# Joined stage of a hybrid decoder layer: silu from tanh with its product on GpSimd, gates' tile first, four inverse batches, longer distances in the plan

## The chip, the cores and the metric

The kernel runs on all 8 cores of one Trainium2 chip. Each core computes 256 of the 2048 output positions and recomputes for itself what these need of the earlier ones; no core exchanges data with another. The metric is the device time in microseconds of the slowest core; lower is better.

## The reference

One decoder layer over 2064 rows (16 meta tokens in front) of width 1024. After a pre-norm one projection gives q, k, v, gates a and b, and z for a gated DeltaNet group of four heads, and q, k, v for eight stick-breaking heads. Then come an output projection and a convolutional gated feed-forward part. The change touches the DeltaNet group:

```python
qkv = silu(causal_dwconv([q, k, v], conv_w))            # 4 taps
beta = sigmoid(b); g = -exp(A_log) * softplus(a + dt_bias)
A = tril(kb k^T * decay, -1);  T = (I + A)^-1           # per chunk of 64 positions
u = T (v*beta);  w = T (k*beta*exp(G))
v_new = u - w S;  o = q_dec S + qk v_new;  S = S*g_last + k_dec^T v_new   # serial over chunks
o = rmsnorm(o, norm_w) * silu(z)
```

## The kernel before

`project_and_delta` is the first of three stages run one after the other (`stick_breaking` and `out_and_ffn` follow). It does the projection and the whole DeltaNet group in one stage, so that matmuls of the projection can fill the waits of the recurrence.

The 2064 rows are 17 tiles (one of 16 rows and 16 of 128), in six blocks. For each block nine output tiles of 128 columns are computed: k0 to k3, ab (the gates), v0 to v3. Behind the last block come twelve short tiles (q, z, sb_q; the last 264 rows only). A product of a k or v tile is 24 matmuls: 8 contraction tiles times three hi/lo passes; ab takes 16. It goes to one of three PSUM ring banks (`ring`, L1204). ScalarE evacuates it twice (L742 into `out` times the last tap, L744 into `stage`) and so frees the bank; VectorE adds three taps (L955, CV); ScalarE applies SiLU (L809, SIL); SyncE stores the tile to HBM, from where F1 and the chunk loads (FL, LC) read it.

Gates: A1, A2, A3 turn the ab rows into decay and beta (exponentials and a logarithm on ScalarE). F1 (per 128-row chunk) makes k^T k times the decay, with a chain over ScalarE (L844), VectorE and GpSimd (`m_w`, `b_col`, `m_low`); MS stores its 32 x 32 blocks. A batch of chunks is loaded (LB) with one block a partition, inverted on VectorE column by column (U: one multiply L943 and one subtract L947 for each of 31 columns), transposed (L1091) and stored (SI). LX loads the inverse back, T1 to T5 build the chunk's factors, and the recurrence takes 34 steps: KS (TensorE L1328, then r on VectorE L1103), SP (TensorE L1340, then state on VectorE L1114, with `state_e` made by GpSimd, L679). For the last six steps V, O, D and OT make the output (FO: its qk and decayed q).

The order of everything is one list, `schedule()`. `main` holds the products, each in `SHARES` = 2 equal parts ("shares", twelve matmuls each); one share is one tick. Each other piece is added with what it needs and a distance in ticks, and is placed at the first tick at which all have been placed that long ago. Every engine walks that list in order and does its part of each event, so a piece whose input is late holds up all behind it on that engine. `BLOCKS`, `BATCHES`, `GROUPS_OF` (columns of the inverse in each tick) and the distances are constants in the text.

## Time and profile before

| | us |
|---|---|
| median of 3 runs | 1239.59 |
| lowest, highest | 1237.3, 1249.07 |
| the profiled execution | 1244.62 |
| its span, core 0 (slowest) | 1242.8 |
| spans of the other cores | 1209.7 to 1237.1 |
| busy in the span: TensorE, VectorE, ScalarE, GpSimd | 1040.8, 702.8, 579.0, 323.0 |
| mean granted clock, of full speed | 0.909 |

Busy times are of the whole span. PE is TensorE, DVE VectorE, ACT ScalarE, POOL GpSimd, SP SyncE. The granted clock is 1.00 at 2.4 GHz and 0.5 at 1.2 GHz. The joined stage covers the first 612 us.

### The profile page before, as it was taken

To read this page: it belongs to the slowest core of one execution; us is meant where nothing else is said; L and a number is where in the kernel's file an instruction comes from. 1 tells how busy PE (TensorE), PEld (TensorE's weight loads), DVE (VectorE), ACT (ScalarE), POOL (GpSimd) and SP (SyncE) were. 2 spreads that over 40 slices of the span, in tenths; PEclk is the share of its full clock that TensorE was granted. 3 is DMA by queue.
4 is the path that set the end of the run, shared out by engine and by line. 5 is a ranking of instruction groups with operands and counts; after the bars stand their busy time and mean duration, and the time that the engine had idled before them with its cause. 6 is when DMAs were issued, how large, how long until landed. Compare 5 with 4: busy or idle time off the path is not lost. (4 is left out here: it accounts for less than half of the span.)

```text
span 1242.8 us, 20572 instructions; the slowest of 8 cores (1209.7 to 1242.8 us)
## 1 busy us (share of the span) xinstructions
PE 1040.8 (84%) x7725; PEld 913.2 (73%) x7725; DVE 702.8 (57%) x1269; ACT 579.0 (47%) x1139; POOL 323.0 (26%) x500
## 2 busy tenths in 40 slices
PE   4898776878888878578567999999998388999996
PEld 4897665767867767556256878787776387999995
DVE  3444486368768589463224444444546248999742
ACT  4556545576475574245122232222322367666642
POOL 1232313124233152022203232222233003444300
PEclk9869897898989899788669999999999599999998
DMA  8354635435445433321176030310000372566551
GB/s 237 96 153 93 159 98 155 99 102 152 102 126 133 119 82 90 75 67 24 32 212 204 1 102 6 98 57 17 1 1 2 118 244 84 175 185 184 188 171 34
DMA packets 113186, 132.80 MB, mean 107 GB/s; under 512 B 34784, under 2 KB 96368, under 8 KB 113088
## 3 DMA queue, kind: packets, MB, share of 16 engines
q1 hardware_dynamic: 113088, 131.49, 37.5%
q8 instruction: 62, 1.02, 0.4%
q14 instruction: 36, 0.29, 0.1%
HBM read 100.11 MB, written 31.35 MB: 106 GB/s over the span
## 5 line engine op out<-in xcount | busy, mean ns | idle before, releaser
L1204 PE MATMUL g_ring<-g_u,g_kept 128*128 128x388 f32 (+3 forms) x864 | 161.8, 347 | 3.5 <-DVE g_kept L1005 3.2
L1204 PE MATMUL g_ring<-g_u,g_left 128*128 128x388 f32 (+3 forms) x672 | 146.3, 377 | 12.2 <-ACT g_stage L744 7.1
L1204 PEld LDWEIGHTS g_ring<-g_u,g_kept 128*128 128x128 f32 x864 | 149.0, 215 | 7.7 <-issue 5.6
L1204 PEld LDWEIGHTS g_ring<-g_u,g_left 128*128 128x128 f32 x672 | 131.0, 223 | 15.8 <-ACT g_stage L744 7.4
L1636 POOL TENSOR_TENSOR s_a_row<-s_a_row,s_c_row 128x768 f32<-128x768 f32 (+5 forms) x53 | 73.7, 1390 | 187.3 <-DVE s_c_row L1741 187.3
L2126 DVE TENSOR_TENSOR f_w_lo<-f_w_raw,f_w_hi 128x1024 fp32r<-128x1024 f32 (+1 forms) x76 | 96.6, 1271 | 43.5 <-ACT f_w_hi L2051 43.3
L955 DVE SCALAR_TENSOR_TENSOR g_out<-g_stage,g_conv_w,g_out 128x384 f32<-128x384 f32 (+1 forms) x144 | 88.8, 616 | 53.9 <-ACT g_stage L744 50.0
L1842 PE MATMUL s_acc<-s_w_hi,s_u 128*128 128x512 f32 x272 | 93.5, 414 | 20.8 <-DMA s_u<-u_d 18.3
L2187 PE MATMUL f_b_acc<-f_u_lo,f_w_hi 128*128 128x258 f32 x352 | 100.2, 285 | 0.0
L2187 PE MATMUL f_b_acc<-f_u_hi,f_w_hi 128*128 128x258 f32 x352 | 100.0, 284 | 0.0
L2187 PE MATMUL f_b_acc<-f_u_hi,f_w_lo 128*128 128x258 f32 x352 | 99.6, 283 | 0.0
L1842 PE MATMUL s_acc<-s_u,s_w_hi 128*128 128x384 f32 (+2 forms) x384 | 92.2, 327 | 0.0
L2051 ACT CAST f_w_hi<-f_w_raw 128x1024 fp32r<-128x1024 f32 (+1 forms) x76 | 77.4, 1020 | 28.1 <-PE f_b_acc L2187 23.4
L1842 PEld LDWEIGHTS s_acc<-s_w_hi,s_u 128*128 128x128 f32 x272 | 53.6, 197 | 36.2 <-DMA s_u<-u_d 18.5
L1741 DVE TENSOR_TENSOR_SCAN s_c_row<-s_c_row,s_floor 128x385 f32<-128x385 f32 (+2 forms) x84 | 72.0, 896 | 13.8 <-POOL s_c_row L1623 12.7
L1761 DVE COPY s_a_t<-s_turned 128x768 f32<-128x768 f32 (+2 forms) x40 | 35.1, 877 | 75.9 <-PE s_turned L1879 75.8
L943 DVE TENSOR_TENSOR g_outer<-g_blk,g_inv 48x87 f32<-48x87 f32 (+21 forms) x155 | 59.4, 383 | 23.7 <-DMA g_blk<-m_blocks 20.2
L1842 PEld LDWEIGHTS s_acc<-s_u,s_w_hi 128*128 128x128 f32 x384 | 66.3, 191 | 3.5 <-issue 3.2
L2187 PEld LDWEIGHTS f_b_acc<-f_u_hi,f_w_lo 128*128 128x128 f32 x352 | 66.8, 190 | 0.0
L2187 PEld LDWEIGHTS f_b_acc<-f_u_hi,f_w_hi 128*128 128x128 f32 x352 | 66.7, 190 | 0.0
L2187 PEld LDWEIGHTS f_b_acc<-f_u_lo,f_w_hi 128*128 128x128 f32 x352 | 66.6, 189 | 0.0
L947 DVE TENSOR_TENSOR g_inv<-g_inv,g_outer 48x87 f32<-48x87 f32 (+21 forms) x155 | 61.4, 396 | 5.3
(266 smaller groups left out, 2296.5 us busy)
## 6 DMA issues: line engine op xcount, KB each, us to landing
f_w_raw<-w_units SPq DMA_DIRECT2D x68, 512.0 KB, 4.6
u_d<-g_u SPq DMA_DIRECT2D x10, 1536.0 KB, 11.3
s_u<-u_d SPq DMA_DIRECT2D x8, 1536.0 KB, 13.8
g_x_in_t<-h SPq DMA_DIRECT2D x16, 512.0 KB, 5.0
g_region<-proj SPq DMA_DIRECT2D x32, 256.0 KB, 3.8
proj<-g_out SPq DMA_DIRECT2D x40, 192.0 KB, 2.2
g_x_in_t<-w_in SPq DMA_DIRECT2D x12, 512.0 KB, 3.6
g_region<-w_in SPq DMA_DIRECT2D x9, 512.0 KB, 7.5
```

The source lines that it names most:

```text
L943: nc.vector.tensor_tensor(part, m[:, j, j + 1:].unsqueeze(2).to_broadcast([n, below, cols]), t[:, j, 0:cols].unsqueeze(1).to_broadcast([n, ...
L947: nc.vector.tensor_tensor(t[:, j + 1:, 0:cols], t[:, j + 1:, 0:cols], part, ALU.subtract)\
L955: nc.vector.scalar_tensor_tensor(out=to, in0=src[:, HX - k:HX - k + wid], scalar=w[:, TAPS - k:TAPS - k + 1], in1=to, op0=ALU.mult, op1=AL ...
L1204: last = nc.tensor.matmul(to, weights(tile, wt)[:, k], u[:, p, b % 2, k, cols], start=(j == 0), stop=(j == len(parts) - 1))
L1636: nc.gpsimd.tensor_tensor(a_row[0:n, r, 0:heads, 0:w], a_row[0:n, r, 0:heads, 0:w], c_row[0:n, r, 0:heads, 1:w + 1], ALU.mult).then_inc(at ...
L1741: last = nc.vector.tensor_tensor_scan(out=line, data0=line, data1=limit[:, ::-1], initial=1.0, op0=ALU.mult, op1=ALU.max)
L1761: nc.vector.tensor_copy(dst, src).then_inc(ev_ok, 1)
L1842: last = nc.tensor.matmul(to, left[lt], right[rt], start=(k == 0 and x == 0), stop=(k == KT - 1 and x == 2))
L2051: nc.scalar.copy(w_hi[:, un % SPLIT, 0:n], w_raw[:, un % RAW, 0:n]).then_inc(wh_ok, 1)
L2126: nc.vector.tensor_tensor(w_lo[:, un % SPLIT, 0:n], w_raw[:, un % RAW, 0:n], w_hi[:, un % SPLIT, 0:n].bitcast(F32), ALU.subtract).then_inc ...
L2187: last = nc.tensor.matmul(result(r)[:, 0:n], w[:, s, k], right(k, v), start=(first and i == 0), stop=(final and i == len(parts) - 1))
```

## The change

- Silu: x·sigmoid(x) is computed as h·(1 + tanh h) with h = x/2. The taps are halved once (GpSimd, event C2), ScalarE writes tanh into the staging slot, GpSimd adds 1 and multiplies (two instructions a tile). The same holds for q and z. For z ScalarE evacuates twice. Evacuation of tile n waits for the product of tile n-2 instead of its taps.
- The ab tile is the first of each block instead of the fifth.
- Blocks (0,3), (3,6), (6,9), (9,11), (11,14), (14,17); three shares of eight matmuls instead of two of twelve; four inverse batches (6, 5, 3, 3 chunks) instead of five, with two columns a tick (four in the last).
- Distances of two or three ticks between the gates' pieces, in F1, between T1 to T5 and between the recurrence's KS and SP (shorter for later steps: `EASY`, `HARD`). The taps are one tick behind their product instead of none.
- `same` is dropped: its use of VectorE goes to `decay`.

```diff
-LONG_TILES = [("k", i) for i in range(GH)] + [("ab", 0)] + [("v", i) for i in range(GH)]
+LONG_TILES = [("ab", 0)] + [("k", i) for i in range(GH)] + [("v", i) for i in range(GH)]
-    BLOCKS = [(0, 2), (2, 5), (5, 8), (8, 11), (11, 14), (14, NT)]
+    BLOCKS = [(0, 3), (3, 6), (6, 9), (9, 11), (11, 14), (14, NT)]
-    SHARES = 2
+    SHARES = 3
-    BATCHES = [(0, 5), (5, 8), (8, 11), (11, 14), (14, NC)]
+    BATCHES = [(0, 6), (6, 11), (11, 14), (14, NC)]
-    GROUPS_OF = [4, 2, 2, 2, 4]
+    GROUPS_OF = [2, 2, 2, 4]
-    KR, VR, ER, VS, ML, OS = 4, 2, 2, 4, 7, 3
+    KR, VR, ER, VS, ML, OS = 4, 2, 2, 4, 8, 3
+    EASY, HARD = 13, 23
-        main = [("XL", 0), ("XL", 1), ("C",), ("WL", 0), ("WL", 1), ("WL", 2), ("WL", 3), ("X1", 0), ("X1", 1),
-                ("X2", 0), ("XL", 2), ("X2", 1), ("XL", 3), ("H", 0), ("H", 1), ("C2",), ("WS", 0), ("WS", 1)]
+        main = [("XL", 0), ("XL", 1), ("C",), ("WL", 0), ("X1", 0), ("WL", 1), ("X1", 1), ("WL", 2), ("X2", 0), ("XL", 2),
+                ("C2",), ("WL", 3), ("X2", 1), ("XL", 3), ("H", 0), ("X1", 2), ("WS", 0), ("X2", 2), ("XL", 4), ("WS", 1),
+                ("H", 1)]
-            at = {4: 0, 9: 1, 13: 2}
+            at = {6: 0, 13: 1, 20: 2}
...
-            chain = [(("SP", s - 1), 1)] if s > 1 else []
-            add(("KS", s), (("T4", c), 1), *chain)
+            slow = 2 if s < EASY else 1
+            chain = [(("SP", s - 1), slow)] if s > 1 else []
+            add(("KS", s), (("T4", c), 2 if s < HARD else 1), *chain)
...
-                add(("SP", s), (("KS", s), 1), (("T5", c), 1), *held)
+                add(("SP", s), (("KS", s), 2 if s < HARD else 1), (("T5", c), 2 if s < HARD else 1), *held)
...
-                    add(("CV", b, i), (("P", b, i, SHARES - 1), 0))
+                    add(("CV", b, i), (("P", b, i, SHARES - 1), 1))
...
-            add(("T4", c), (("T1", c), 1), *slots)
-            add(("T3", c), (("T2", c), 1))
-            add(("T5", c), (("T4", c), 1), (("T3", c), 1), *([(("SP", 2 * c - 2), 0)] if c >= 2 else []))
+            add(("T4", c), (("T1", c), lag), *slots)
+            add(("T3", c), (("T2", c), lag))
+            add(("T5", c), (("T4", c), lag), (("T3", c), lag), *([(("SP", 2 * c - 2), 0)] if c >= 2 else []))
...
-            add(("A2", b), (("A1", b), 1))
-            add(("A3", b), (("A2", b), 2))
+            add(("A2", b), (("A1", b), 2))
+            add(("A3", b), (("A2", b), 3))
...
-                add(("F1", c), (("TR", c), 1), (("FL", c), 4), (("A3", b), 1), *([(("F1", c - 1), 2)] if c else []),
+                add(("F1", c), (("TR", c), 2), (("FL", c), 4), (("A3", b), 2), *([(("F1", c - 1), 2)] if c else []),
...
+            def swish(to, from_, n):
+
+                pool.wait_ge(tanh_ok, n + 1)
+                nc.gpsimd.tensor_scalar(from_, from_, 1.0, None, ALU.add).then_inc(raised_ok, 1)
+                pool.wait_ge(raised_ok, n + 1)
+                nc.gpsimd.tensor_tensor(to, from_, to, ALU.mult).then_inc(silu_ok, 1)
+
...
+                if kind == "SIL":
+                    n, w = conv_at[a], width(a[0])
+                    swish(out[:, n % OS, 0:w], stage[:, n % 2, 0:w], n)
...
+                elif kind == "C2":
+                    pool.wait_ge(tables_in, TABLES)
+                    nc.gpsimd.tensor_scalar(conv_w[:], conv_w[:], 0.5, None, ALU.mult).then_inc(taps_ok, 1)
...
                 if n >= 2:
-                    act.wait_ge(conv_ok, n - 1)
+                    act.wait_ge(silu_ok, n - 1)
...
-                    nc.scalar.activation(out[:, n % OS, 0:w], out[:, n % OS, 0:w], ACT.Silu).then_inc(silu_ok, 1)
+                    nc.scalar.activation(stage[:, n % 2, 0:w], out[:, n % OS, 0:w], ACT.Tanh).then_inc(tanh_ok, 1)
```

## Rows read from the trace of the kernel before

**Rows 1.** First line of the page.

```profile
span 1242.8 us, 20572 instructions; the slowest of 8 cores (1209.7 to 1242.8 us)
```

**Rows 2.** Stretches of the joined stage: busy us (instructions) of each engine, then clock, DMA.

```profile
17.00:133.00 116.00, 102.67 (x574) 98.77 (x575) 54.93 (x104) 67.38 (x133) 27.08 (x46) 0.87 0.51 138
133.00:445.00 312.00, 250.67 (x1944) 223.61 (x1942) 203.27 (x450) 179.44 (x383) 89.29 (x147) 0.89 0.46 120
445.00:537.00 92.00, 67.68 (x675) 59.44 (x674) 71.42 (x153) 42.05 (x103) 23.34 (x28) 0.91 0.31 84
537.00:612.00 75.00, 60.13 (x550) 39.88 (x550) 31.67 (x85) 30.46 (x108) 19.01 (x28) 0.81 0.13 29
```

**Rows 3.** Timeline, product shares of twelve matmuls: start, us, engine, line.

```profile
94.57 2.38 PE L1204 MATMUL g_ring<-g_u,g_kept 128*128 128x388 f32 x12
...
516.32 1.72 PE L1204 MATMUL g_ring<-g_u,g_kept 128*128 128x264 f32 x12
...
526.48 2.99 PE L1204 MATMUL g_ring<-g_u,g_kept 128*128 128x264 f32 x12
```

**Rows 4.** TensorE's waits, 17 to 537 us: total us, times, longest.

```profile
PE g_b_r L1328 <- DVE g_state L1114: 22.3, 12, 6.6
PE g_b_m L1299 <- DMA g_x<-inverse: 15.6, 3, 8.1
PE g_b_s L1340 <- DVE g_r L1103: 8.1, 9, 1.8
...
PE g_ring L1204 <- ACT g_stage L744: 7.5, 5, 3.2
```

**Rows 5.** Timeline of TensorE: last product share, first and tenth KS behind it.

```profile
534.94 1.72 PE L1204 MATMUL g_ring<-g_u,g_kept 128*128 128x264 f32 x12
...
540.95 0.66 PE L1328 MATMUL g_b_r<-g_state,g_region 128*64 128x128 f32 x8 [1.66 <-DVE g_state L1114]
...
601.20 1.11 PE L1328 MATMUL g_b_r<-g_state,g_region 128*64 128x128 f32 x4
```

**Rows 6.** Groups by line, ScalarE: busy us, mean ns, idle before.

```profile
L809 ACT ACT_TABLE_LOAD x29 | 37.2, 1283 | 0.5
...
L844 ACT ACT_TABLE_LOAD x17 | 21.8, 1283 | 0.3
```

**Rows 7.** Groups by line and shape, GpSimd.

```profile
L679 POOL TENSOR_TENSOR g_state_e<-g_state,g_e_last 128x512 f32<-128x512 f32 x33 | 37.1, 1125 | 95.4 <-DVE g_state L1114 95.4
...
L668 POOL TENSOR_TENSOR g_m_w<-g_m_w,g_b_col 128x256 f32<-128x256 f32 x17 | 13.3, 782 | 1.3
...
L674 POOL COPY g_m_low<-g_m_w 128x128 f32<-128x128 f32 x17 | 6.7, 397 | 0.0
```

**Rows 8.** Timeline, a GpSimd multiply and VectorE instructions beside and behind it.

```profile
487.76 2.01 POOL L687 TENSOR_TENSOR g_q_sq<-g_q 128x1056 f32<-128x1056 f32 x1
487.99 1.90 DVE L943 TENSOR_TENSOR g_outer<-g_blk,g_inv 48x112 f32<-48x112 f32 x1
489.93 0.27 DVE L947 TENSOR_TENSOR g_inv<-g_inv,g_outer 48x112 f32<-48x112 f32 x1
```

**Rows 9.** Timeline of the start.

```profile
17.32 10.49 PE L1204 MATMUL g_ring<-g_u,g_kept 128*128 128x148 f32 x48 [3.16 <-DVE g_kept L1005]
...
24.41 0.38 ACT L742 ACTIVATE g_out<-g_ring,g_conv_w 128x144 f32<-128x144 f32 x1 [6.80 <-DMA g_norm_w<-gdn_norm_w]
...
30.43 1.28 DVE L964 SCALAR_TENSOR_TENSOR g_x_in_t<-g_x_in_t,g_rstd_x,g_w_row 128x1024 f32<-128x1024 f32 x1 [0.81 <-POOL g_rstd_x L634]
...
33.77 1.52 DVE L972 TENSOR_TENSOR g_u<-g_ring,g_u 128x512 fp32r<-128x512 f32 x2
```

**Rows 10.** Groups by line, VectorE (the taps by shape).

```profile
L955 DVE SCALAR_TENSOR_TENSOR g_out<-g_stage,g_conv_w,g_out 128x384 f32<-128x384 f32 x120 | 79.9, 666 | 37.8 <-ACT g_stage L744 34.6 <-DVE g_u L972 0.3
...
L947 DVE TENSOR_TENSOR g_inv<-g_inv,g_outer 48x87 f32<-48x87 f32 (+21 forms) x155 | 61.4, 396 | 5.3
L943 DVE TENSOR_TENSOR g_outer<-g_blk,g_inv 48x87 f32<-48x87 f32 (+21 forms) x155 | 59.4, 383 | 23.7 <-DMA g_blk<-m_blocks 20.2
```

More of the change, by code:

```diff
@@ L209, in schedule @@
                 add(("ST", n), (("Q", n, SHARES - 1), 1))
-        for t in range(2, NT):
-            if t > 3:
+        for t in range(3, NT):
+            if t > 4:
                 add(("XL", t), (("X2", t - 2), 0))
@@ L327, in project_and_delta @@
         m_w, g_tri = m_.sb("m_w", [P, 2, GH, H]), m_.sb("g_tri", [P, 2, GH, H])
-        decay, same = m_.sb("decay", [P, GH, H]), m_.sb("same", [P, GH, H])
+        decay = m_.sb("decay", [P, GH, H])
         m_low = m_.sb("m_low", [P, ML, GH, S])
@@ L378, in project_and_delta @@
         ring_free = m_.sems("ring_free", RING)
-        tap_ok, conv_ok, silu_ok, convq_ok, siluq_ok, qs_stored = (
-            m_.sem(n) for n in "tap_ok conv_ok silu_ok convq_ok siluq_ok qs_stored".split())
+        tap_ok, taps_ok, conv_ok, tanh_ok, raised_ok, silu_ok, convq_ok, qs_stored = (
+            m_.sem(n) for n in "tap_ok taps_ok conv_ok tanh_ok raised_ok silu_ok convq_ok qs_stored".split())
         ab_ps, ain_ok, aneg_ok, aexp_ok, one_ok, ln_ok, soft_ok, g_ok, beta_ok, rate_ok = (
@@ L623, in triangle @@
                 nc.gpsimd.tensor_tensor(g_tri[:, n % 2], heads(half_tri), at(c, g, H), ALU.mult).then_inc(gtri_ok, 1)
+            def swish(to, from_, n):
[3 more added lines that the diff above has]
+                nc.gpsimd.tensor_tensor(to, from_, to, ALU.mult).then_inc(silu_ok, 1)
             for ev in EVENTS:
                 kind, a = ev[0], ev[1:]
-                if kind == "X1":
+                if kind == "SIL":
+                    n, w = conv_at[a], width(a[0])
+                    swish(out[:, n % OS, 0:w], stage[:, n % 2, 0:w], n)
+                elif kind == "SILQ":
+                    n, = a
+                    swish(q[:, SHORT_TILES[n][1]], stage[:, n % 2, 0:QW], len(CONVS) + n)
+                elif kind == "Q" and a[1] == SHARES - 1 and SHORT_TILES[a[0]][0] == "z":
+                    n = a[0]
+                    pool.wait_ge(evac_ok, NBK * NL + n + 1)
+                    swish(z[:, SHORT_TILES[n][1]], stage[:, n % 2, 0:QW], len(CONVS) + n)
+                elif kind == "X1":
                     t, = a
@@ L757, in evacuate_short @@
                     nc.scalar.copy(stage[:, n % 2, 0:HX + QW], src[:, 0:HX + QW]).then_inc(free, 1)
-                elif kind == "sb_q":
+                elif kind == "z":
+                    nc.scalar.activation(stage[:, n % 2, 0:QW], src[:, 0:QW], ACT.Tanh, scale=0.5).then_inc(tanh_ok, 1)
+                    nc.scalar.activation(z[:, i], src[:, 0:QW], ACT.Copy, scale=0.5).then_inc(evac_ok, 1)
+                    act.wait_ge(evac_ok, NBK * NL + n + 1)
+                    act.sem_inc(free, 1)
+                else:
                     for s in range(OS):
@@ L812, in _ @@
                     act.wait_ge(convq_ok, n + 1)
-                    nc.scalar.activation(q[:, SHORT_TILES[n][1]], q[:, SHORT_TILES[n][1]], ACT.Silu).then_inc(siluq_ok, 1)
+                    nc.scalar.activation(stage[:, n % 2, 0:QW], q[:, SHORT_TILES[n][1]], ACT.Tanh).then_inc(tanh_ok, 1)
                 elif kind == "A2":
@@ L1079, in _ @@
                         dve.wait_ge(ksq_ok, c)
-                    nc.vector.tensor_tensor(same[:], m_w[:, c % 2], heads(half_eye), ALU.mult).then_inc(eye_ok, 1)
+                    nc.vector.tensor_tensor(decay[:], m_w[:, c % 2], heads(half_eye), ALU.mult).then_inc(eye_ok, 1)
                     dve.wait_ge(eye_ok, c + 1)
-                    nc.vector.tensor_reduce(k_sq[:, c % 2], same[:], AX_X, ALU.add).then_inc(ksq_ok, 1)
+                    nc.vector.tensor_reduce(k_sq[:, c % 2], decay[:], AX_X, ALU.add).then_inc(ksq_ok, 1)
                 elif kind == "U":
```

36 lines of the change are left out of this document (15 added, 21 removed).

## The prediction, made before the changed kernel was run

> **What bounds the kernel now.** I read the page first. The profiled span is 1242.8 us [rows 1]. The joined stage ends at about 612 us and the other two stages take the remaining 631. Nothing in the diff reaches those two, so I leave them at 631 us and work on the first 612.
>
> The stretches of that stage come next [rows 2]. From the first product to the end (17 to 612 us, 595 us) TensorE is busy 481.1 us and idle 113.9: 13.3 us in 17 to 133, 61.3 in 133 to 445, 24.3 in 445 to 537 and 14.9 in the tail. VectorE is busy 361 us, ScalarE 319 and GpSimd 159 of these 595. No engine is full; TensorE, which takes its instructions in order, comes closest and waits for results of the others. The granted clock costs it more: (1 - clock) times each stretch is 15 + 34 + 8 + 14 = 72 us. Twelve product matmuls of 264 columns take 1.72 us at 2.4 GHz and 2.99 us at 1.2 GHz [rows 3]; the slow ones come right after the longest wait for the state, 6.6 us [rows 4]. Waiting is paid twice, once as idle time and once as slow clock behind it.
>
> The waits of TensorE between 17 and 537 us say for whom it waits [rows 4]: 22.3 us for the new state, 8.1 for r (both are the recurrence: KS needs the state of SP, SP needs r of KS), 15.6 for the inverse to come back from HBM, 7.5 for ScalarE to free a ring bank. Each of these is an instruction put in TensorE's order too close behind what it needs. The events stand one product share apart, and a share of twelve 384-column matmuls lasts 2.38 us [rows 3]; in that time the other engines must do evacuation, three taps, SiLU and a recurrence step.
>
> Last, the tail. The last product share ends at 534.94 + 1.72 = 536.7 us. Behind it stand ten passes of L1328, from the 25th recurrence step on, the first at 540.95 and the last at 601.20: 60.25 / 9 = 6.7 us apart; only 11 us of pure ending remain after the tenth starts [rows 5]. So 75 us of the stage run with no product to fill the waits.
>
> **The change part by part.** The sum is made against this profiled execution, 1244.6 us by its own time (span 1242.8); the median of the three runs shown is 1239.6, so I take 5 us off at the end for that.
>
> *Table loads.* There are 29 loads before a SiLU and 17 before the decay exponential of F1 at 1283 ns each [rows 6]; the loads around the logarithm come on top and stay. Functions alternate and each alternation costs a load. With tanh in the place of SiLU, about 54 loads go if tanh lies in the table that exp needs: 54 x 1.283 = 69 us of ScalarE. ScalarE is busy 319 of 595 us, so this isn't worth 69 us; it is worth the part somebody waits for, 7.5 us of bank waits and part of what is late behind F1. I count it inside the body term below. The Trainium skill, ScalarE: Activation LUTs, section on table sets, puts exp and tanh in one set and prices a switch at about 2.66 us; by that price 144 us of ScalarE would go. The trace has 1.283 us a load, with 0.5 us idle over 29 of them.
>
> *The product on GpSimd.* Each of 48 k/v tiles, 4 q and 4 z tiles gets a one-input add and a two-input multiply on GpSimd. The trace has no such shape. Two-input rows are 782 ns for 256 columns [rows 7] and 2.01 us for 1056 [rows 8], so 384 columns lie near 0.97 us; the one-input copy of 128 columns takes 397 ns [rows 7], and I take 0.5 us for 384 columns (bounds 0.4 and 0.97, the copy and the two-input row). 32 wide tiles x 1.47 + 24 narrow ones (256 to 272 columns) x 1.2 = 76 us (bounds 65 and 100). GpSimd rises from 159 to 235 us, still under half. It does not compete for TensorE's time, but it has two effects. First, the multiply and VectorE exclude each other: the 2.01 us multiply of q_sq runs at 487.76, and the 112-element VectorE multiply that starts at 487.99 takes 1.90 us, the subtract of the same size behind it 0.27 [rows 8]. The multiplies are 32 x 0.97 + 24 x 0.78 = 50 us; VectorE is busy 361 of 595 us and most of that is two-input work, so I expect 0.6 x 50 = 30 us more on VectorE (bounds 0 and 50). The Trainium skill says it in GPSIMD Engine Reference, Key points: the SBUF interfaces are shared with VectorE, with contention against VectorE instructions that read two SBUF inputs. By that rule every overlap counts, which is the upper bound of 50 us, and it speaks against this part of the change; the trace agrees in the one pair shown. Second, a staging slot is free only after this multiply, so ScalarE's evacuation of tile n waits for the GpSimd work of tile n-2 where it waited for the taps. Queued behind it on ScalarE are the bank release and with it the next product. The new plan puts tap event, SiLU event and next use 1, 2 and 6 shares behind the product; two tiles are over 9 us, so I cost it at nothing, and the cover is GpSimd's lag being under two tiles. GpSimd also multiplies the taps by 0.5 once, in front of the statistics of tile 2.
>
> *Start.* Block 0 needs three tiles of x where it needed two. The first product starts at 17.32 us, and ScalarE waits 6.8 us for the tables, until 24.41 [rows 9]. Now GpSimd waits for the tables in front of the normalisation of tile 2. The tables are issued some 3 us earlier and behind less weight traffic, so I take 21 us. In the kernel before, tile 2 is scaled from 30.43 us on and its split ends at 33.77 + 1.52, 4.9 us later [rows 9]: the first product starts at 26, 9 us later than now. Block 0 is 276 columns instead of 148; at the low clock of this phase that is (249 - 218) ns x 192 = 6 us more (249 ns from 2.99/12, 218 from 10.49/48). Block 3 is 260 instead of 388 wide: 192 x (2.38 - 1.72)/12 = -10.6. Start term: 9 + 6 - 10.6 = about **+5**.
>
> *Inverse batches.* Four instead of five batches of 31 columns; a column is one multiply and one subtract, 383 + 396 ns [rows 10]. One batch is 25 us of VectorE with its transposing copy, which pays for the 30 us above. But two columns now stand in each share of eight matmuls, where they stood in each share of twelve. A tile of 384 columns is then six columns = 4.7 us, plus taps 2.0 (3 x 666 ns), plus about 3.3 of splitting, scaling, step and F1 work = 10 us of VectorE, against 2 x 2.38 = 4.8 us of product and about 2.6 of other TensorE work (F1, T1 to T5 and two steps of a chunk, an estimate) = 7.4. In a batch (16 shares, 5.3 tiles) VectorE falls behind by 2.6 x 5.3 = 14 us, and the longer distances absorb some 5. The first batch is thinner than before (4 columns in each share) and the last equals before, so two batches x about 8 = 16 us of new TensorE waits.
>
> *Gates first, longer distances.* With ab as tile 0, its chain (A1, A2, A3) is done before the keys of the block are there, so F1, MS and the batch are due some four tiles earlier in the block. Working through the due times, a stage of 198 shares gets its last inverse stored at about share 176; steps below 13 are four shares apart, those to 23 three, the others two; step 12 falls at about 139, step 22 at 169, step 30 at 188, step 34 at 195. All ten steps of today's tail then lie in front of the last product share, save perhaps one. A product wait for state or r has two shares (3 us and what stands between) where it had one. Of the 98.9 us of idle time before 537 I take away two thirds of the recurrence's (20 of 30.4), ten of the inverse's 15.6, and 20 of the rest (keys, banks, the A and F1 chains that waited for ScalarE): 50. Less the 16 of the inverse density: body term **-34**. Distances cost nothing themselves as long as the steps end in time; if not, each late step returns 6 us.
>
> *Tail.* 75.3 us (536.7 to 612) shrink to the pure ending, 11 us, and one late step, 15 in all. TensorE was busy 60.1 us in the tail at a clock of 0.81; of it about 45 us at 2.4 GHz move in front of the last product. 75 - 15 - 45: **-15**.
>
> *Clock.* 72 us are lost to it. The idle time in the body falls from 99 to 65 us and the tail with its 0.81 mostly goes, but start and inverse batches keep theirs. I take a fifth beside the part in the tail term: **-15** (bounds 0 and -35).
>
> Sum: 5 - 34 - 15 - 15 = -59, from which I take back 9 for the 30 us of VectorE slowed by GpSimd, about a third of which falls where VectorE is last: -50. 1244.6 - 50 = 1194.6, and 5 off for this execution's place over the median: **1190 us**.
>
> **Rivals.**
> 1. *VectorE becomes the bound* (12%). GpSimd's 50 us of multiplies fall into the batches, where VectorE already needs 10 us against 7.4. Then all 16 shares of each of the four batches run at VectorE's pace: 30 us instead of 9 and 16 become 30. 1190 + 35 = 1225. For it: rows 8; against: VectorE is busy only 203 of 312 us in the middle.
> 2. *The other side: GpSimd gates the banks* (9%). GpSimd takes its queue in order. If it stands in F1's chain (waiting for k_sq, 17 times) or for a state when tanh of the next tile is ready, the evacuation two tiles on waits, three ring banks fill, and TensorE stops and falls to 1.2 GHz. It decides from the point where GpSimd's lag passes two tiles, 15 us. At 4 us for one tile in two, 24 x 4 = 96 us, with the sum's -50 this ends at 1190 + 96 = 1286. Against it: GpSimd is idle 95 us for the state alone [rows 7], waits that the plan puts behind what they need.
> 3. *The steps don't end before the products* (10%). The gain of the distances is given back by spacing: five or six steps of 6 us stay in the tail, 1190 + 33 = 1223.
> 4. *The loads don't go* (4%): tanh sits in another table than exp. ScalarE keeps 69 us, the body term loses 15: 1205.
> 5. *Nearly all waits go* (10%): body idle under 30 us and the clock with it, 1190 - 35 - 15 = 1140 to 1170.
>
> **How the numbers follow.** The forecast itself (1172 to 1208) has 55%, the rivals the rest. I take 1% (12 us, so 1227 and 1252) as about what a measurement of this kernel can tell from no change. Rivals 1 and 3 lie just under that bound with half their chance, so faster gets 0.55 + 0.10 + 0.04 + half of 0.22 = 0.80, less 0.02 for unknowns; same 0.12; slower 0.10. The range of 8 in 10 leaves out rival 2 and part of 5 and 3: 1160 to 1234.
>
> **What would show it.** the 29 + 17 loads before SiLU and F1's exponential gone, one beside each logarithm left; first product near 26 us; one or two passes of the KS line behind the last product share instead of ten; TensorE's waits for state and r under 12 us in total; GpSimd near 235 us in the stage; the taps' mean above 666 ns; the stage's end near 562. The prediction fails if bank waits (the product behind the staging copy) exceed 20 us, if the stage's last product isn't followed within 20 us by its end, or if idle time grows in the batches by more than 30 us.

## The result and the profile after

| | before | after |
|---|---|---|
| median | 1242.81 us (8 runs) | 1255.72 us (8 runs, 1251.02 to 1261.75) |
| ratio | | **1.0114**, 95% interval 1.0079 to 1.0149 |
| the profiled execution's own time | 1244.6 us | 1254.27 us |
| first product, last product's end, stage's end | 17.3, 536.7, 611 us | 28.5, 618.4, 624.5 us |

Slower by 1.1%, where 1190 us was forecast: sign and range both missed. Below, ratios are to the kernel before on the same chip, and one point is 0.01 of it, 12.4 us. Some executions of any kernel here run a few per cent longer at a lower clock; the medians count them and the ratios leave them out on both sides, so the ratios are what is compared.

First the page of the kernel after, span and busy time of each engine; it answers to [rows 1].

```profile
span 1252.5 us, 20573 instructions; the slowest of 8 cores (1231.9 to 1252.5 us)
...
PE 1024.0 (82%) x7725; PEld 894.1 (71%) x7725; DVE 692.3 (55%) x1206; ACT 508.7 (41%) x1089; POOL 427.5 (34%) x613
```

The two stages behind the joined one take 628 us (631 before): all of the loss is in the joined stage. Its stretches (columns as in [rows 2]):

```profile
17.00:155.00 138.00, 97.76 (x617) 90.73 (x618) 70.89 (x120) 58.01 (x129) 65.52 (x101) 0.89 0.53 154
155.00:481.00 326.00, 247.19 (x2071) 217.18 (x2070) 204.91 (x442) 135.94 (x372) 147.93 (x199) 0.90 0.38 105
481.00:625.00 144.00, 118.07 (x1054) 93.62 (x1052) 76.02 (x169) 57.69 (x176) 49.38 (x62) 0.84 0.21 57
...
17.00:618.40 601.40, 460.68 (x3726) 400.29 (x3726) 350.44 (x727) 249.97 (x669) 261.93 (x359) 0.88 0.38 106
```

The tail is gone as planned: 6.1 us run behind the last product share, against 75. But the stretch from 17 us to that share's end, which had 99 us of idle TensorE [rows 2], now has 601.4 - 460.7 = 141. TensorE's waits in the stage, which answer to [rows 4]:

```profile
PE g_b_m L1295 <- DMA g_front_k<-proj: 32.3, 4, 14.7
PE g_b_r L1350 <- DVE g_state L1136: 23.8, 14, 3.9
PE g_ring L1226 <- ACT g_stage L767: 19.0, 9, 4.6
PE g_b_s L1362 <- DVE g_r L1125: 13.6, 8, 2.6
...
PE g_b_m L1321 <- DMA g_x<-inverse: 8.9, 5, 6.7
PE g_b_m L1321 <- DVEq L1099: 8.1, 1, 8.1
PE g_ring L1240 <- ACT g_stage L767: 7.3, 2, 3.8
```

State and r together are 37.4 us, and the waits for them were to fall below 12. The keys that F1 multiplies come last from HBM (32.3 us), where the kernel before waited 7.9:

```profile
PE g_b_m L1273 <- DMA g_front_k<-proj: 7.9, 1, 7.9
```

The products' waits for a bank (staging copy, L767) went from 7.5 to 19.0, and the transposes of x (L1240), which use the same ring, wait another 7.3 for that copy. T2, the first matmul that uses the loaded inverse (L1321), waits 8.9 for the load and once 8.1 for VectorE to free its bank (L1099).

ScalarE did get its relief. Groups of table loads, which answer to [rows 6]: only those beside the logarithm are left, and no line of F1's exponential is among them.

```profile
L847 ACT ACT_TABLE_LOAD x6 | 7.7, 1283 | 0.1
L831 ACT ACT_TABLE_LOAD x6 | 7.7, 1283 | 0.1
```

With one more, 13 loads stand in the stage where there were 67. The Trainium skill (ScalarE: Activation LUTs, the section on table sets) puts exp and tanh in one set; that holds here. ScalarE's busy time in the stage fell from 319 to 252 us, and the kernel didn't get faster. GpSimd's two instructions a tile, by shape, and one group of VectorE's taps:

```profile
L632 POOL TENSOR_SCALAR g_stage<-g_stage 128x384 f32<-128x384 f32 x32 | 41.2, 1287 | 75.2 <-ACT g_stage L831 75.2
L634 POOL TENSOR_TENSOR g_out<-g_stage,g_out 128x384 f32<-128x384 f32 x32 | 33.3, 1040 | 2.7
...
L632 POOL TENSOR_SCALAR g_stage<-g_stage 128x272 f32<-128x272 f32 x8 | 7.7, 961 | 13.3 <-ACT g_stage L831 13.3
...
L634 POOL TENSOR_TENSOR g_out<-g_stage,g_out 128x256 f32<-128x256 f32 x8 | 6.4, 800 | 0.7
```

```profile
L977 DVE SCALAR_TENSOR_TENSOR g_out<-g_stage,g_conv_w,g_out 128x384 f32<-128x384 f32 x96 | 66.5, 692 | 5.3 <-ACT g_stage L767 2.2 <-DVE g_u L994 0.5
```

The silu takes 2.33 us of GpSimd for a wide tile and 115 us in the stage, where 1.47 and 76 were forecast. The Trainium skill (GPSIMD Engine Reference, 4.1 Engine selection) calls a one-input operation there roughly line rate and a two-input one about twice VectorE's time. The runs say otherwise of the first: at 384 columns the one-input add takes 1287 ns and the two-input multiply 1040, so the add is the dearer of the two.

### The profile page after: what moved, and what is told of

Read it like the earlier page. It is cut to its first block and busy times, and to the rows that moved or that the text cites. A ratio compares the mean times of both kernels' runs of the same rounds, so it can differ in the third digit from the quotient of the medians.

```text
span 1252.5 us, 20573 instructions; the slowest of 8 cores (1231.9 to 1252.5 us)
## 1 busy us (share of the span) xinstructions
PE 1024.0 (82%) x7725; PEld 894.1 (71%) x7725; DVE 692.3 (55%) x1206; ACT 508.7 (41%) x1089; POOL 427.5 (34%) x613
## 5 line engine op out<-in xcount | busy, mean ns | idle before, releaser
L1226 PE MATMUL g_ring<-g_u,g_left 128*128 128x388 f32 (+2 forms) x720 | 146.7, 357 | 18.6 <-ACT g_stage L767 18.6
L1226 PE MATMUL g_ring<-g_u,g_kept 128*128 128x388 f32 (+7 forms) x816 | 154.0, 340 | 8.2 <-DVE g_u L994 6.2
L1226 PEld LDWEIGHTS g_ring<-g_u,g_left 128*128 128x128 f32 x720 | 128.8, 209 | 25.2 <-ACT g_stage L767 20.8
L1226 PEld LDWEIGHTS g_ring<-g_u,g_kept 128*128 128x128 f32 x816 | 133.8, 209 | 13.7 <-DVE g_u L994 6.4
L632 POOL TENSOR_SCALAR g_stage<-g_stage 128x384 f32<-128x384 f32 (+3 forms) x56 | 63.1, 1127 | 126.1 <-ACT g_stage L831 104.7
L977 DVE SCALAR_TENSOR_TENSOR g_out<-g_stage,g_conv_w,g_out 128x384 f32<-128x384 f32 (+2 forms) x144 | 93.2, 647 | 7.4 <-ACT g_stage L767 2.7
L2073 ACT CAST f_w_hi<-f_w_raw 128x1024 fp32r<-128x1024 f32 (+1 forms) x76 | 77.2, 1017 | 28.1 <-PE f_b_acc L2209 23.5
L1763 DVE TENSOR_TENSOR_SCAN s_c_row<-s_c_row,s_floor 128x385 f32<-128x385 f32 (+2 forms) x84 | 71.9, 895 | 13.7 <-POOL s_c_row L1645 12.6
L831 ACT ACTIVATE g_stage<-g_out 128x384 f32<-128x384 f32 (+2 forms) x48 | 23.5, 490 | 117.9 <-DVE g_out L977 117.8
```

The lines of the kernel that those rows point to most:

```text
L632: nc.gpsimd.tensor_scalar(from_, from_, 1.0, None, ALU.add).then_inc(raised_ok, 1)
L831: nc.scalar.activation(stage[:, n % 2, 0:w], out[:, n % OS, 0:w], ACT.Tanh).then_inc(tanh_ok, 1)
L977: nc.vector.scalar_tensor_tensor(out=to, in0=src[:, HX - k:HX - k + wid], scalar=w[:, TAPS - k:TAPS - k + 1], in1=to, op0=ALU.mult, op1=AL ...
L1226: last = nc.tensor.matmul(to, weights(tile, wt)[:, k], u[:, p, b % 2, k, cols], start=(j == 0), stop=(j == len(parts) - 1))
L1763: last = nc.vector.tensor_tensor_scan(out=line, data0=line, data1=limit[:, ::-1], initial=1.0, op0=ALU.mult, op1=ALU.max)
L2073: nc.scalar.copy(w_hi[:, un % SPLIT, 0:n], w_raw[:, un % RAW, 0:n]).then_inc(wh_ok, 1)
```

## Where the time is lost inside the stage

The four inverse batches (31 columns each) lie at 172 to 216, 311 to 358, 409 to 458 and 500 to 538 us. Stretches of the kernel after:

```profile
172.00:216.00 44.00, 29.47 (x134) 28.17 (x135) 38.57 (x86) 11.39 (x29) 15.09 (x16) 0.73 0.31 90
311.00:358.00 47.00, 35.20 (x220) 30.96 (x219) 43.46 (x99) 18.07 (x50) 17.47 (x16) 0.90 0.22 63
409.00:458.00 49.00, 41.06 (x359) 34.51 (x359) 46.72 (x99) 26.67 (x75) 20.21 (x18) 0.93 0.31 89
500.00:538.00 38.00, 23.06 (x177) 19.07 (x177) 33.81 (x81) 9.61 (x26) 7.78 (x8) 0.67 0.22 70
```

In these 178 us VectorE (third pair) is busy 162.6, or 91%; TensorE is busy 128.8 and the granted clock is 0.67 in the last one. VectorE is the fullest engine of the batches. The kernel before has five of them:

```profile
161.00:198.00 37.00, 23.35 (x130) 21.25 (x128) 33.20 (x86) 16.37 (x33) 6.54 (x7) 0.82 0.23 62
251.00:324.00 73.00, 61.12 (x509) 53.33 (x508) 57.65 (x132) 46.95 (x106) 27.63 (x39) 0.93 0.47 125
339.00:412.00 73.00, 63.36 (x513) 55.00 (x512) 54.73 (x122) 44.98 (x100) 23.71 (x34) 0.91 0.48 128
433.00:493.00 60.00, 48.04 (x494) 41.67 (x493) 52.60 (x111) 37.21 (x83) 23.21 (x34) 0.97 0.30 82
514.00:543.00 29.00, 18.12 (x193) 15.16 (x193) 26.49 (x70) 11.30 (x38) 3.18 (x3) 0.88 0.20 54
```

There VectorE is busy 224.7 of 272 us, 83%, and TensorE idles 58.0 us. In the four batches of after it idles 49.2, which is less in all and more of the stretch (28% against 21%). So the batches are denser, but the idle time that the stage gained isn't in them: over the whole stage it rose from 113.9 to 144.5 us, and outside the batches from 56 to 95. What grew over the stage is the wait for the keys (24 us more), the waits for the staging copy (19 more, with the transposes) and the start, where the first product comes 11 us later.

The timeline of the second batch shows how a busy VectorE reaches TensorE:

```profile
337.55 0.42 DVE L965 TENSOR_TENSOR g_outer<-g_blk,g_inv 80x252 f32<-80x252 f32 x1
...
338.34 1.92 DVE L977 SCALAR_TENSOR_TENSOR g_out<-g_stage,g_conv_w,g_out 128x384 f32<-128x384 f32 x3
...
340.29 0.52 ACT L831 ACTIVATE g_stage<-g_out 128x384 f32<-128x384 f32 x1 [7.00 <-DVE g_out L977]
...
340.72 0.56 ACT L765 ACTIVATE g_out<-g_ring,g_conv_w 128x384 f32<-128x384 f32 x1
...
341.18 0.47 ACT L767 COPY g_stage<-g_ring 128x388 f32<-128x388 f32 x1
...
341.70 2.62 PE L1226 MATMUL g_ring<-g_u,g_left 128*128 128x388 f32 x8 [2.96 <-ACT g_stage L767]
```

The taps stand behind inverse columns on VectorE. ScalarE, in order, stands 7.00 us at tanh for them, and behind tanh are the next tile's evacuation and the staging copy that frees the bank; TensorE stands 2.96 us. ScalarE's waits of this kind total:

```profile
ACT g_stage L831 <- DVE g_out L977: 117.8, 35, 8.7
```

That is 39.0 us in the kernel before and 77.5 in the changed plan with SiLU on ScalarE (`a_silu_act`).

## Experiments: the silu

**a_silu_act**: the changed kernel with SiLU back on ScalarE, on its own output; GpSimd does neither add nor multiply. The main line:

```diff
-   nc.scalar.activation(stage[:, n % 2, 0:w], out[:, n % OS, 0:w], ACT.Tanh).then_inc(tanh_ok, 1)
+   nc.scalar.activation(out[:, n % OS, 0:w], out[:, n % OS, 0:w], ACT.Silu).then_inc(silu_ok, 1)
```

> The changed kernel with SiLU on ScalarE again (in place, one instruction a tile; the halving of the taps becomes a multiply by 1), the new plan kept. Theory G (the silu on GpSimd is what costs: 1.29 + 1.04 us a wide tile in the way of the next evacuation, of the store and of GpSimd's other work): 1255 - 20 = 1235 or below, TensorE's waits for staging and for the keys of F1 fall from 26 and 32 us to about 10 each. Theory P (the plan is what costs; a tick is eight matmuls now, so a distance of four ticks before a load from HBM is used is 6.1 us where it was 9.5): within 8 us of 1255, or slower, as about 46 table loads of 1.28 us come back.

1228.06 us, ratio 0.9866 (0.9827 to 0.9906). The loads are back (29 + 17 and the rest) and the kernel is 2.5 points faster than the changed one. So the silu from tanh on GpSimd costs 31 us in this plan. TensorE waits 22.4 us for the keys where the changed kernel waits 32.3, 9.4 for r (13.6), and 1.5 for VectorE at T2 with none for the inverse's load (17.0 together). The waits for the staging copy don't fall, 15.5 + 12.6 = 28.1 us against 26.3. Theory G had the time, and neither of the two waits that it named came down to 10. Its batches:

```profile
164.00:203.00 39.00, 27.99 (x144) 26.68 (x143) 35.05 (x86) 16.48 (x34) 3.68 (x7) 0.81 0.36 108
293.00:336.00 43.00, 34.43 (x229) 29.85 (x227) 39.78 (x99) 22.54 (x55) 7.89 (x8) 0.96 0.24 68
385.00:430.00 45.00, 38.32 (x351) 32.38 (x352) 42.46 (x101) 28.88 (x76) 9.40 (x8) 0.96 0.38 99
465.00:503.00 38.00, 24.72 (x183) 20.53 (x184) 33.39 (x84) 10.43 (x29) 4.43 (x4) 0.64 0.25 70
```

Four batches in 165 us with 150.7 of VectorE, against 178 with 162.6: with GpSimd's silu beside it the same VectorE work takes 12 us longer, and the batches take 13. Over the whole stage VectorE is busy 330.7 us here and 351.8 in the kernel after. Of these 21 us, 13.9 are in the inverse's multiplies and subtracts (85.4 and 99.3 us) and 3.6 in the taps.

**b_silu_pool**: the kernel before with tanh and the two GpSimd instructions, plan and blocks as they were. The main line:

```diff
-   nc.scalar.activation(out[:, n % OS, 0:w], out[:, n % OS, 0:w], ACT.Silu).then_inc(silu_ok, 1)
+   nc.scalar.activation(stage[:, n % 2, 0:w], out[:, n % OS, 0:w], ACT.Tanh).then_inc(tanh_ok, 1)
```

> The kernel before with only the silu of the change (tanh on ScalarE, addition and product on GpSimd, taps halved once). Theory G: slower than before by 10 us or more, 1253 or above, though some 46 table loads go. Theory P: same as before or faster, 1230 to 1243.

1260.32 us, ratio 1.0101 (1.0057 to 1.0144): about 12 us lost in the old plan too. The add took 1242 ns for 384 columns.

**a_no_add**: the changed kernel without the add and its wait, so the output is tanh times h.

```diff
-                nc.gpsimd.tensor_scalar(from_, from_, 1.0, None, ALU.add).then_inc(raised_ok, 1)
-                pool.wait_ge(raised_ok, n + 1)
```

> The changed kernel without the addition of 1 on GpSimd (left out, so silu is computed as h times tanh h): 56 instructions of 0.86 to 1.29 us less, 63 us of GpSimd, and its latency off each tile. Theory G: about half of what a_silu_act gains, 1255 - 12 = 1243. Theory P: within 5 us of 1255.

1244.68 us, ratio 1.0009 (0.9976 to 1.0043): the add alone is worth 1.05 points, 13 us.

**s_dummy** and **s_dummy_wait**: `a_silu_act` with work on GpSimd that nobody needs, at the places of the silu; the second first waits, as the silu does, for ScalarE's result of that tile. 112 one-input and 144 two-input instructions of 144 columns, each followed by a wait for itself.

```diff
+                        nc.gpsimd.tensor_scalar(spare[:], spare[:], 1.0, None, ALU.mult).then_inc(raised_ok, 1)
...
+                        nc.gpsimd.tensor_tensor(spare[:], spare[:], spare[:], ALU.mult).then_inc(raised_ok, 1)
```

> The same without the wait, so GpSimd never stands in its queue for a tile. What is left is its time and the exclusion with VectorE. If the exclusion costs, as rival 1 of the prediction says: 1228 + 15 or more. If the standing in the queue costs: near 1228, and s_dummy_wait well above it.

> a_silu_act (new plan, SiLU on ScalarE, 1228 us) with work on GpSimd that nobody waits for, at the place where silu's was and behind the same kind of wait (until the tile's SiLU is done): two additions-like and two or three products of 144 columns on a tile of its own, some 2.3 us a wide tile. If the cost of 27 us comes from GpSimd's time, from its queue standing in that wait and from the exclusion with VectorE: 1228 + 18 = 1246 or above. If it comes from the chain (the store, the next evacuation and F1's keys wait for the product): within 8 us of 1228.

```profile
L636 POOL TENSOR_SCALAR g_spare<-g_spare 128x144 f32<-128x144 f32 x112 | 79.7, 712 | 5.4
L638 POOL TENSOR_TENSOR g_spare<-g_spare 128x144 f32<-128x144 f32 x144 | 73.9, 513 | 11.6
```

s_dummy: 0.9981 (0.9953 to 1.0009), 1.15 points above a_silu_act, with VectorE 12.8 us busier in the stage (343.5 against 330.7). Its four batches take 174 us with 158 of VectorE, 91% again. Work on GpSimd whose result nobody needs costs 14 us, through VectorE and through GpSimd's own later pieces, which stand behind it; the two aren't separated. It had 154 us of work where the silu has 115, so this is rather an upper value for that share. s_dummy_wait: 1.001 (0.9976 to 1.0044); its interval overlaps that of s_dummy, so what the place in GpSimd's queue costs (3 or 4 us by the medians' ratio) isn't separated. The rest of the 31 us, some 13, is put down to the chain from tanh to whoever needs silu; that is a remainder of ratios whose intervals are 3 to 5 us wide on either side, not measured by itself. The waits named under a_silu_act speak for the keys' store and not for the staging slot.

**a_product_dve**: the changed kernel, the two GpSimd instructions replaced by one on VectorE.

```diff
+                nc.vector.scalar_tensor_tensor(out=to, in0=from_, scalar=1.0, in1=to, op0=ALU.add, op1=ALU.mult)\
+                  .then_inc(silu_ok, 1)
```

> The changed kernel with silu's addition and product as one instruction on VectorE ((tanh + 1) times h, 0.62 us at 384 columns) right behind tanh, GpSimd free of it. About 46 table loads (59 us of ScalarE) stay away, VectorE gets 56 x 0.58 = 32 us more and stands while tanh runs. If ScalarE's loads matter on the way of a tile: below 1228, near 1220. If VectorE is what TensorE waits for: 1235 to 1245.

1222.66 us, ratio 0.9818 (0.9767 to 0.987): 3.0 points better than the changed kernel. The instruction takes 576 ns at 384 columns. VectorE, busy 351.8 us in the stage with the product on GpSimd, is busy 358.2 with the product on itself: moving it away had saved VectorE 6 us.

**b_product_dve**: the same in the plan of before.

> The kernel before with SiLU as a tanh on ScalarE and its product as one instruction on VectorE; plan and blocks stay. In the changed plan this product took 33 us off the changed kernel and 5 off the same plan with SiLU on ScalarE. Theory 1 (table loads cost little on the path, so their removal is worth about the same in either plan): 3 to 8 us below before, near 1236. Theory 2 (in the old plan the loads sit on the path of the evacuations, 54 of them): 12 us or more below before. Rival (VectorE, now with 54 more instructions of half a microsecond, is nearer the path in the old plan): at or above before.

1233.37 us, ratio 0.9905 (0.9873 to 0.9938): without the loads, and with the product on VectorE, the old plan gains 12 us, as theory 2 had it. This is the gain after the product is paid (27.5 us of VectorE in the changed plan); what the loads alone are worth no run shows.

## Experiments: the plan

**a_far6** and **s_far6**: six shares in place of four between a load from HBM and its use (`FL`, and likewise `LC` and `LX`), in the changed kernel and in `a_silu_act`.

```diff
-                add(("F1", c), (("TR", c), 2), (("FL", c), 4), (("A3", b), 2), *([(("F1", c - 1), 2)] if c else []),
+                add(("F1", c), (("TR", c), 2), (("FL", c), 6), (("A3", b), 2), *([(("F1", c - 1), 2)] if c else []),
```

> The changed kernel with six ticks instead of four between a load from HBM (FL, LC, LX) and its use (F1, T1, T2, TO, FO), which is 9.1 us of products, about what four ticks were before. Theory P: TensorE's 32 us behind the keys of F1 fall under 12 and the time by 15 to 25 us, to about 1235. Theory G: the store is late, not the load's distance: under 8 us gained, and the ends of inverse batches come later.

> a_silu_act with six ticks instead of four before a load from HBM is used. a_far6 gained about 10 us over the changed kernel. If that was the missing time between load and use: a_silu_act shows 22 us of waits for F1's keys, so 1228 - 10 = 1218. If six ticks only helped to hide silu's lateness: within 5 us of 1228.

a_far6: 1.0014 (0.998 to 1.0049), 1.0 point (12 us) better than the changed kernel; the wait for the keys fell from 32.3 to 8.7 us, so half of what TensorE stopped waiting there it lost elsewhere, and the gain lies between the two theories. s_far6: 0.9807 (0.9751 to 0.9863), 0.6 points below a_silu_act with overlapping intervals. Four shares were 4 x 2.38 = 9.5 us of product work before and are 4 x 1.59 = 6.3 now: a distance left alone in the diff had become shorter.

**s_near**: `a_silu_act` with the distances of before, three shares kept (some of the lines):

```diff
-    EASY, HARD = 13, 23
+    EASY, HARD = 0, 0
-            lag = 2 if c < 14 else 1
+            lag = 1
```

> a_silu_act (1228 us) with the distances of before between the recurrence's, F1's and the gates' pieces and taps at once behind their product; shares, blocks, batches and gates' place of the change. By the prediction's working the distances took away 50 us of waits: 1228 + 25 or more. If a distance of two ticks of eight matmuls is hardly more than one of twelve, so that most of the term was an error of mine: within 8 us of 1228.

1.0225 (1.0155 to 1.0294), 3.6 points above a_silu_act. The whole stage on core 3:

```profile
17.00:628.00 611.00, 476.64 (x3738) 415.25 (x3738) 331.95 (x730) 323.69 (x729) 144.25 (x249) 0.87 0.36 104
```

TensorE idles 134 us of it, against 116 in a_silu_act, and is busy 19 us longer at a lower clock (0.87 and 0.91). So with three shares the longer distances bring about 45 us, near the 50 of waits that the prediction gave them.

**b_shares3**: the kernel before with three shares of eight matmuls; the places in a block that are counted in shares move with it (two more lines).

```diff
-    SHARES = 2
+    SHARES = 3
```

> The kernel before with one number changed: each wide tile's products are cut into three shares in place of the before kernel's number, so a step between two pieces of the recurrence is shorter, while the distances, counted in such steps, stay as they were. Theory 1 (the changed plan's shorter steps ate most of what its longer distances bring): 25 to 35 us above the kernel before, ratio 1.02 or more, with the waits for the inverse, the gates' results and the state well above the 15.6, 8.1 and 22.3 us of before. Theory 2 (the number of shares is neutral, the lost gain lies elsewhere): within 8 us of before.

1.0299 (1.0114 to 1.0485): 3 points, 37 us, lost by the shorter share alone; the interval, from two executions, leaves anything from 14 to 60 us. Theory 1 had the size and not the waits. On the slowest core these lead (whole stage):

```profile
PE g_b_m L1308 <- DVEq L1077: 19.1, 2, 10.1
PE g_ring L1204 <- ACTq L733: 18.7, 5, 6.0
PE g_ring L1204 <- DVE g_u L972: 12.8, 1, 12.8
```

They are waits for a bank that VectorE or ScalarE frees late: T3 behind F1's work on VectorE, products behind the evacuation of the gates' tile and behind VectorE's splitting of x. The wait for the state is 9.8 us and that for the keys 8.9, no more than before (22.3 and 7.9). In its five batches TensorE idles 53 us, against 58: here too the loss is outside them.

**s_two**: `a_silu_act` with two shares and the distances of before; order, blocks and four batches stay. Beside the lines of `s_near`:

```diff
-    SHARES = 3
+    SHARES = 2
```

> The changed plan with SiLU on ScalarE, but two shares per wide tile and the distances of before: of the plan only the order of the tiles, the blocks with their opening and the four batches remain. Theory 1 (three shares and the longer distances cancel each other, and what the plan gains comes from the rest): 1222 to 1234 us, like the 1228 us with three shares and the longer distances. Theory 2 (the two together are worth what the prediction gave them, some 40 us less, and the rest of the plan costs time): 1245 us or more.

0.9612 (0.9522 to 0.9703, from two executions), 2.5 points below a_silu_act. Neither theory had this: the pair doesn't cancel and doesn't gain, it costs 31 us. Between s_near and s_two the distances are equal and only the share differs: 6.1 points, twice what b_shares3 shows in the plan of before. Stretches of core 5 of this run, the two middle batches:

```profile
286.00:351.00 65.00, 54.16 (x432) 47.54 (x431) 50.74 (x116) 33.42 (x78) 17.47 (x33) 0.95 0.46 126
371.00:438.00 67.00, 57.45 (x586) 49.33 (x586) 51.79 (x118) 42.44 (x104) 19.82 (x34) 0.95 0.31 82
```

Sixteen shares now last 65 and 67 us and not 43 and 45, VectorE is busy 77 to 78% of them, and TensorE executes 432 and 586 matmuls where it executed 229 and 351. In the batches the share's length sets how many columns VectorE must do per unit of TensorE's work. On this core the last product ends at 501.4 us and the stage at 561.0, so a tail of 60 us is back, and the stage still ends 30 us earlier than in a_silu_act. Waits for state before the last product are 9.7 us (23.3 in a_silu_act's stage).

**a_two**: the changed kernel, GpSimd's silu kept, with the same two shares and distances.

> The changed kernel with its silu on GpSimd kept, but two shares per wide tile and the distances of before. With SiLU on ScalarE the same step took 22 us off (1228 to 1206), since steps, products and their evacuations then stood less in each other's way. If the silu's cost (28 us in the changed plan, 17 in that of before) and the pair's add up, 1256 less 22 gives 1234, a ratio of 0.99. If the silu on GpSimd cost so much because three shares and the longer distances leave it no slack, it costs under 15 us here: 1221 or less. If the step bounds the stage by itself (GpSimd's 263 us of work and VectorE's waits for it), 1245 or more.

0.9811 (0.9727 to 0.9894), 3.0 points below the changed kernel and 2.0 above s_two. The time, 1214.6 us, is in the range of the second theory, but by the ratios the silu costs 25 us here and not under 15, as the pair cost more than the 22 us assumed: the two causes add up within the intervals.

**s_ab5**, **s_blocks**, **s_five**: `a_silu_act` with the gates' tile fifth; with the blocks and opening of before (batches end at 5, 11, 14); with five batches.

```diff
-LONG_TILES = [("ab", 0)] + [("k", i) for i in range(GH)] + [("v", i) for i in range(GH)]
+LONG_TILES = [("k", i) for i in range(GH)] + [("ab", 0)] + [("v", i) for i in range(GH)]
```

```diff
-    BLOCKS = [(0, 3), (3, 6), (6, 9), (9, 11), (11, 14), (14, NT)]
+    BLOCKS = [(0, 2), (2, 5), (5, 8), (8, 11), (11, 14), (14, NT)]
```

```diff
-    BATCHES = [(0, 6), (6, 11), (11, 14), (14, NC)]
+    BATCHES = [(0, 6), (6, 9), (9, 11), (11, 14), (14, NC)]
```

> a_silu_act with the gates' tile fifth in each block again. If its place at the front carries the plan's gain (F1, MS and the inverse some four tiles earlier): 1240 or above. If F1 is held by the keys, which are three or four tiles behind the gates anyway: within 6 us of 1228.

> a_silu_act with the blocks and the opening of before (two tiles of x in block 0, inverse batch 0 of five chunks, batch 1 of six). The start term of the prediction was +5; the trace of the change starts its first product 11 us later and ends block 0 13 us later. If that lag is carried to the end: 1228 - 10 = 1218. If the wider block 0 gives it back (more products stand behind the same weights, block 3 is narrower): 1228 or above.

> The changed plan with SiLU on ScalarE and five batches of the inverse in place of four (steps 0 to 6, 6 to 9, 9 to 11, 11 to 14 and the rest), so one batch more of its small instructions. By the prediction's density term four batches are cheaper than more: expected 3 to 8 us above the 1228 us of this plan with four. If the batch's cost lies in its latency and not in its count, a smaller batch is ready sooner and the time is equal or below 1228.

Gates fifth 0.9889 (0.9848 to 0.993) and five batches 0.9917 (0.9882 to 0.9952): both intervals overlap that of a_silu_act, so differences of 3 and 6 us aren't told from none. Old blocks 0.9976 (0.9943 to 1.001): 1.1 points worse, although the first product starts at 16.2 us and not at 27.6. The changed blocks, opening and batches together pay for the late start.

**p_far6_start** and **p_two_start**: product on VectorE and taps halved behind the third tile's statistics; the first with the changed plan and six shares for loads, the second with two shares and the distances of before.

```diff
+                    if t == 2:
+                        pool.wait_ge(tables_in, TABLES)
+                        nc.gpsimd.tensor_scalar(conv_w[:], conv_w[:], 0.5, None, ALU.mult).then_inc(taps_ok, 1)
```

> All that helped in one: silu's product on VectorE (1222.7 alone), six ticks before a load from HBM is used (4.5 us less with SiLU on ScalarE), and the taps halved behind the statistics of tile 2 and not in front of them (3 us earlier first product). If they add: 1222.7 - 4.5 - 3 = 1215. If TensorE is by now held by the recurrence alone: 1220 to 1224.

> The same two shares and short distances, with the SiLU product as one instruction on VectorE and the taps halved behind the third tile's statistics. By theory 1, 1214 to 1224 us, as the version with three shares, longer distances and six steps for the loads (1216); by theory 2, 1235 us or more.

p_far6_start: 1215.89 us, 0.9784 (0.9726 to 0.9842). p_two_start: **1190.31 us, 0.9564 (0.9506 to 0.9623)**, the fastest of all, 4.4% under before, and below both theories' ranges; its interval overlaps that of s_two. Its span:

```profile
span 1190.3 us, 20517 instructions; the slowest of 8 cores (1171.2 to 1190.3 us)
```

## Why the prediction was wrong, step by step

The forecast put the stage's end near 562 us; it came at 624.5. The sum failed at two of its terms: the silu on GpSimd, taken at 9 us, costs 31 net of the table loads that it saves, and of the body term, taken at -34, nothing came. In points of ratio the 62 us are the silu (2.5) and the pair of shares and distances (2.5 to 3.0): with both taken back (s_two) the ratio is 0.9612, or 1195 us against the 1242.8 of the result. That this is close to the 1190 forecast is chance, as s_two is another kernel.

1. *Table loads*: right. 13 remain of 67, and they weren't priced at their 69 us. b_product_dve puts the gain, product on VectorE paid, at 12 us.
2. *The product on GpSimd*, "I take 0.5 us for 384 columns": wrong, and its upper bound of 0.97 too. The copy in [rows 7] takes 397 ns for 128 columns; carried over by width it gives 1.19 us, and 1.287 was measured. I treated a row of 128 columns as if nearly all of it were fixed cost. 115 us in the place of 76, GpSimd 263 in the stage and not 235.
3. *Exclusion*: the size was near (VectorE 21 us longer, 30 said), the weight was wrong. "About a third" of it, where VectorE is last, took back 9 us. In the batches 12 us more of VectorE stand beside 13 us more of time, and in s_dummy 12.8 us of VectorE beside 14. That the one makes the other is read from these sums and from VectorE's 91% in each, not tested apart from GpSimd's own lateness.
4. *"I cost it at nothing"*, the wait of the evacuation for the product two tiles on: nearly right. ScalarE waits only 2.2 us for GpSimd's product in front of an evacuation, and TensorE's waits for the staging copy are 26.3 us, 28.1 with SiLU on ScalarE. What did grow is ScalarE's wait at tanh for the taps, 117.8 us against 77.5, and behind it TensorE's waits for the keys, r and T2. The price missing from the sum is that of silu's lateness for the store and F1, which the step didn't name.
5. *Inverse batches*: the density came, the added waits of 16 us didn't. VectorE is at 91% over the four batches (83% in the five of before), also without GpSimd's part (150.7 of 165 us in a_silu_act). But in a middle batch, 5.3 tiles, it works 43.5 and 46.7 us, 8.2 and 8.8 a tile and not 10, and TensorE idles 49.2 us in all four, against 58.0 before. The sign of failure that the prediction set, idle time in the batches growing by more than 30 us, did not appear. Of rival 1 (12%) the condition is there and the price isn't: the lost time lies outside the batches.
6. *Longer distances*, "has two shares (3 us and what stands between) where it had one": the failing step of the body term. At a given share length the term is good (s_near: 45 us for the 50). But two short shares were counted against one long one only as a gain, and what the short share costs everything else was put at nothing. b_shares3 prices it at 37 us in the plan of before, s_near against s_two at 6.1 points, some 76 us, in the changed one; a_silu_act against s_two leaves a net loss of 31 us for shares and distances together. The lost time shows as late keys in the changed plan (a_far6 gives 12 us back) and as late banks in b_shares3. State and r are 37.4 us, against 30.4 before and the 12 forecast. The body's idle time was to fall by 34 us and rose by 42, of it 11 at the start.
7. *Tail*: right, 6.1 us behind the last share for 15, and all steps but the last piece in front. But a short tail isn't a gain by itself: s_two has 60 us of tail and is 31 us faster. What the tail alone is worth no run separates.
8. *Start*: 28.5 us for 26. The 21 us taken for the tables were 22.17. The halving of the taps stood 13.3 us for the tables on GpSimd, with the statistics of the third tile behind it:

```profile
22.17 0.35 POOL L663 TENSOR_SCALAR g_conv_w<-g_conv_w 128x48 f32<-128x48 f32 x1 [13.30 <-DMA g_norm_w<-gdn_norm_w]
22.60 0.19 POOL L652 TENSOR_SCALAR g_var_x<-g_ssq_x 128x1 f32<-128x1 f32 x1
```

9. *Clock*: -15 was forecast. (1 - 0.88) x 607.5 = 73 us are lost to it in the stage, 72 before: nothing gained. The term hung on the idle time falling, and it rose.

Of the rivals, 1 has its condition and not its cost (step 5); 2 (the banks gated by GpSimd) has 19.0 us of waits, the longest 4.6, and not 96; 3, 4 and 5 did not occur.

**Open.** What makes up the remainder of 13 us of the silu. Why two long shares beat three short ones: of the 28.8 us between the stages of a_silu_act (573.8 us from 17 us to the stage's end) and s_two (545.0), 14.4 are idle time and 14.4 TensorE's busy time (clock 0.91 and 0.92). The wait for the state fell from 23.3 to 10.9 us, nearly as much as the idle time; why the state comes in time at 2.38 us of product between its pieces and not at twice 1.59 isn't shown. Two shares with the longer distances weren't tried, nor three shares with fewer columns of the inverse in each; so what the short share costs by distance and what by density isn't split. The plan's own gain of 3.9 points in s_two is attributed to blocks (about 1.1, measured with three shares) and otherwise not split.

## What to carry to other kernels

When work is paced in slots, a change of the slot's length changes every distance and every density that is counted in slots; write each one out in microseconds before and after, the untouched ones too. In a stretch where a second engine is 90% busy its added time can pass to the whole one to one (12 us beside 13 here), so an average share of 60% says little. And count idle time by stretch before and after, not after alone: the batches have 49 us of it here, and had 58 before. Before moving elementwise work from VectorE to GpSimd, set the time that the move takes off VectorE against what the shared access puts back: here the product would cost VectorE 27.5 us (358.2 less 330.7), 21 of them came back from GpSimd's 115 us beside it, and those 115 us stood in a chain.

## What the runs showed of the hardware that was not expected

- A one-input instruction with an immediate on GpSimd costs more than a two-input multiply of the same shape: the add 1287 against 1040 ns at 384 columns, a multiply by 1.0 712 against 513 at 144 (the quickest of each 562 and 425, so it isn't an effect of what runs beside).
- GpSimd's work lengthens VectorE's instructions without any wait in the trace: VectorE's stage total rose by 21 us beside 115 us of silu and by 12.8 beside 154 us of narrow dummy work. The inverse's multiplies and subtracts took 13.9 of the 21 us; a tap grew only from 669 to 692 ns.
- Taking away 54 table loads, 69 us of ScalarE, brought about 12 us of time with silu's product paid on VectorE.
